# Row scales on a diagonal in one tensor product, late squares grouped, down blocks summed in every second unit

**Trace summary.** How to read it: one execution, slowest core, us unless ns; L and a number is a source line. 1 busy time by engine, 2 the same in 40 slices (tenths; PEclk the granted TensorE clock), 3 DMA queues, 4 the chain that set the end, 5 groups by cost and what they waited for, 6 DMA issues and landing times.

```text
span 1004.7 us, 11823 instructions; the slowest of 8 cores (1000.5 to 1004.7 us)
## 1 busy us (share of the span) xinstructions
PE 974.6 (97%) x4552; PEld 801.8 (80%) x4552; DVE 659.9 (66%) x591; ACT 480.9 (48%) x617; POOL 324.6 (32%) x265
## 2 busy tenths in 40 slices
PE   4999999999999999999999999999999999999996
PEld 3778888888888888878888888888877788877885
DVE  3899767867866655664565426775373578569885
ACT  5763333334333333353446224644464576468773
POOL 0388869779764544402000000552000002010000
PEclk9999999999999999999999999999999999999999
DMA  8546668577634224368985427534552299999940
GB/s 258 202 158 240 212 249 304 202 269 290 213 116 158 90 68 140 135 191 260 319 284 190 168 91 244 188 106 100 180 193 84 77 279 287 313 343 324 356 158 21
DMA packets 55352, 202.37 MB, mean 201 GB/s; under 512 B 5248, under 2 KB 5760, under 8 KB 45440
## 3 DMA queue, kind: packets, MB, share of 16 engines
q1 hardware_dynamic: 53712, 196.37, 57.8%
q10 hardware_dynamic: 1584, 5.24, 2.5%
HBM read 160.70 MB, written 40.89 MB: 201 GB/s over the span
## 4 chain that ended last, share of the span: by engine, by line
PE 86%; ACT 4%; DVE 3%; POOL 3%; DMA 2%; issue 1%; SPq 0%; ACTq 0%; POOLq 0%; DVEq 0%
PE ps L1642 27%; PE ps L1643 27%; PE ps L1644 27%; PE ps L1874 1%; DMA b_raw<-in_x_t 1%; ACT square_out L768 1%; DMA ring_def<-in_w_in_q 1%; PE ps L1893 1%; DVE spread L1278 1%; ACT rights L811 1%; PE ps L1885 1%; DVE ring_def_r L1187 1%; POOL sums L617 1%; ACT b_raw L808 1%; POOL rstd L618 0%
## 5 line engine op out<-in xcount | busy, mean ns | idle before, releaser
L1642 PE MATMUL ps<-rights,left_ring 128*128 128x512 f32 x624 | 245.2, 393 | 14.3 <-DVE rights L1222 13.6
L1644 PE MATMUL ps<-rights,left_ring 128*128 128x512 f32 x624 | 244.2, 391 | 0.0
L1643 PE MATMUL ps<-rights,left_ring 128*128 128x512 f32 x624 | 244.1, 391 | 0.0
L1642 PEld LDWEIGHTS ps<-rights,left_ring 128*128 128x128 f32 x624 | 118.1, 189 | 40.0 <-issue 15.2
L1643 PEld LDWEIGHTS ps<-rights,left_ring 128*128 128x128 f32 x624 | 118.0, 189 | 25.1 <-issue 0.5
L1644 PEld LDWEIGHTS ps<-rights,left_ring 128*128 128x128 f32 x624 | 117.8, 189 | 24.4
L1251 DVE TENSOR_TENSOR left_ring<-block_sums,left_ring 128x512 fp32r<-128x512 f32 x80 | 83.5, 1051 | 16.9 <-ACT left_ring L835 16.8
L1251 DVE TENSOR_TENSOR left_ring<-unit_raw,left_ring 128x512 fp32r<-128x512 f32 x60 | 76.1, 1269 | 22.9 <-ACT left_ring L835 22.9
L835 ACT ACTIVATE left_ring<-unit_raw 128x512 fp32r<-128x512 f32 x60 | 37.3, 630 | 101.2 <-PE ps L1644 60.3
L647 POOL TENSOR_TENSOR block_sums<-unit_raw 128x512 f32<-128x512 f32 x40 | 59.3, 1482 | 45.1 <-DVE left_ring L1251 45.1
L835 ACT ACTIVATE left_ring<-block_sums 128x512 fp32r<-128x512 f32 x80 | 49.9, 625 | 32.0 <-PE ps L1644 32.0
(11 more groups left out here) (424 smaller groups left out, 2257.6 us busy)
## 6 DMA issues: line engine op xcount, KB each, us to landing
ring_def<-down_steps SPq DMA_DIRECT2D x25, 512.0 KB, 8.8
unit_raw<-in_ffn_w_gate SPq DMA_DIRECT2D x22, 512.0 KB, 7.2
unit_raw<-in_ffn_w_up SPq DMA_DIRECT2D x22, 512.0 KB, 7.2
down_raw<-in_ffn_w_down SPq DMA_DIRECT2D x11, 1024.0 KB, 5.9
down_steps<-down_sums SPq DMA_DIRECT2D x11, 1024.0 KB, 5.8
down_steps<-hid_sums SPq DMA_DIRECT2D x11, 768.0 KB, 6.2
ring_def<-in_ffn_w_gate_up SPq DMA_DIRECT2D x7, 1024.0 KB, 14.6
ring_gh<-down_steps SPq DMA_DIRECT2D x12, 512.0 KB, 7.4
```

Of the source, the lines that this page charges most:

```text
L1642: pe.matmul(dst, lh, rh, start=first, stop=False, skip_group_check=read_on_the_way)
L1643: pe.matmul(dst, lh, rl, start=False, stop=False, skip_group_check=read_on_the_way)
L1644: return pe.matmul(dst, ll, rh, start=False, stop=last, skip_group_check=read_on_the_way)
```

**Timings so far.**

| | before |
|---|---|
| time, median of 3 | 1005.22 us |
| time of the profiled execution | 1006.41 us |
| its span on the slowest core | 1004.7 us |
| spans of the 8 cores | 1000.5 to 1004.7 us |
| TensorE matmul busy | 974.6 us (97%) |
| VectorE busy | 659.9 us (66%) |
| ScalarE busy | 480.9 us (48%) |
| GpSimd busy | 324.6 us (32%) |
| granted TensorE clock, mean by core | 0.995 to 0.998 |
| chain that ended last, by engine | PE 86%, ACT 4%, DVE 3%, POOL 3%, DMA 2%, issue 1% |

**Computes.**

```python
def rmsnorm(x, g):
    return x * rsqrt(mean(x * x, axis=-1) + EPS) * g
def swiglu(x, w_gate, w_up, w_down):
    return (silu(x @ w_gate) * (x @ w_up)) @ w_down

h = h + 0.5 * rmsnorm(swiglu(rmsnorm(h, ffn1_pre_g), ...), ffn1_post_g)
h = h + rmsnorm(concat(sgu(...), stick_breaking_attention(...)) @ w_out, mix_post_g)
h = h + rmsnorm(cross_attention(rmsnorm(h, xa_pre_g), rmsnorm(mem, mem_norm_g)), xa_post_g)
h = h + 0.5 * rmsnorm(swiglu(rmsnorm(h, ffn2_pre_g), ...), ffn2_post_g)
out = rmsnorm(h, final_norm_g)
```

**Patch.** The four operations that put scales on a diagonal become one product of the identity and the scales, both read with a stride of zero. ScalarE does the squares of tiles 4 to 7 together, ahead of `row_copied(0)`, and makes t1 and t4 later; VectorE makes t4's sum and the splits of t1 and t4 later, and two of unit 1's left splits earlier. The down blocks are loaded, summed and stored at units 2, 3, 4, 6, 8, ... 20 instead of 2, 3, 4, 5, ... 12. In the second feed-forward the splits of the stream are placed anew among the operations on the hidden block.

```diff
+        SUMMED_AT = [2, 3] + list(range(4, UNITS - 1, 2))
...
-                if u - 3 < CHUNKS:
-                    rights_store(u - 3)
-                if u - 2 < CHUNKS:
-                    raw_load(u - 2)
+                if u - 1 in SUMMED_AT:
+                    rights_store(SUMMED_AT.index(u - 1))
+                if u in SUMMED_AT:
+                    raw_load(SUMMED_AT.index(u))
...
-                if u - 2 < CHUNKS:
+                if u in SUMMED_AT:
                     for s in range(4):
-                        down_sum(u - 2, s)
+                        down_sum(SUMMED_AT.index(u), s)
...  # ScalarE
             t_hi("t2", t_raw("t2"))
-            t_hi("t1", t_raw("t1"), -1.0)
-            for t in range(4, 6):
+            for t in range(4, NT):
                 x_square(t)
             row_copied(0)
-            for t in range(6, NT):
-                x_square(t)
+            t_hi("t1", t_raw("t1"), -1.0)
             for q in range(2):
                 next_left_hi(q)
-            act.wait_ge(norm0["t_raw"], 3)
-            t_hi("t4", t_raw("t4"))
...
             next_left_hi(4)
+            act.wait_ge(norm0["t_raw"], 3)
+            t_hi("t4", t_raw("t4"))
...
-            for n in range(N_GU[1], N_DOWN[0] + 1):
+            for n in range(N_GU[1], N_DOWN[0]):
                 next_hi(n)
...
-                for n in range(ahead + 3 * j, min(ahead + 3 * j + 2, len(stream))):
+                for n in range(ahead + 3 * j, min(ahead + 3 * j + 2, len(stream))) if j else (N_DOWN[0],):
                     next_hi(n)
...
-                for n in range(ahead + 3 * j + 2, min(ahead + 3 * j + 3, len(stream))):
+                for n in range(ahead + 3 * j + 2 * (j > 0), min(ahead + 3 * j + 3, len(stream))):
                     next_hi(n)
...  # VectorE
+            for n in range(2):
+                first_left_lo(1, n)
             minus_t1_raw()
-            for n in range(4):
+            for n in range(2, 4):
                 first_left_lo(1, n)
...
-            dve.wait_ge(norm0["t_raw"], 2)
-            dve.tensor_tensor(t_raw("t4"), block_raw(2), t_raw("t2"), ALU.subtract).then_inc(norm0["t_raw"], 1)
-            dve.wait_ge(norm0["t_raw"], 3)
...
-                for j in range(4):
-                    t = 4 * half + j
-                    done = dve.tensor_scalar(diagonals[:, j * P:(j + 1) * P], ident[:, :], rstd[:, NT + t:NT + t + 1], None, ALU.mult)
-                done.then_inc(norm0["diagonals"], 1)
+                scales = rstd[:, NT + 4 * half:NT + 4 * half + 4]
+                dve.tensor_tensor(diagonals.rearrange("p (j c) -> p j c", c=P), ident[:, :].unsqueeze(1).to_broadcast([P, 4, P]),
+                                  scales.unsqueeze(2).to_broadcast([P, 4, P]), ALU.mult).then_inc(norm0["diagonals"], 1)
...
             diagonal(0)
+            dve.wait_ge(norm0["t_raw"], 2)
+            dve.tensor_tensor(t_raw("t4"), block_raw(2), t_raw("t2"), ALU.subtract).then_inc(norm0["t_raw"], 1)
             t_lo("t2", 1, t_raw("t2"))
-            t_lo("t1", 2, t_raw("t1"), -1.0)
             first_scaled(0)
             diagonal(1)
+            t_lo("t1", 2, t_raw("t1"), -1.0)
             for q in range(2):
                 next_left_lo(q)
-            t_lo("t4", 3, t_raw("t4"))
...
-            t_lo("t3", 4, b22_raw[:, :, :])
+            t_lo("t3", 3, b22_raw[:, :, :])
             next_left_lo(4)
+            dve.wait_ge(norm0["t_raw"], 3)
+            t_lo("t4", 4, t_raw("t4"))
...
-            ahead = N_DOWN[0] + 1
...
-                block_ahead = range(ahead + 3 * j, min(ahead + 3 * j + 3, len(stream)))
-                for n in block_ahead[:1] if j else (N_DOWN[0],):
-                    next_lo(n)
+                if j < CHUNKS - 1:
+                    next_lo(N_DOWN[j])
...
-                for n in block_ahead[1:] if j else block_ahead:
+                for n in (N_GU[j + 2], N_GU[j + 2] + 1) if j + 2 < CHUNKS else (N_DOWN[-1],) if j == CHUNKS - 2 else ():
                     next_lo(n)
...  # TensorE
-            T_NUMBER = {6: 1, 5: 2, 4: 3, 7: 4}
+            T_NUMBER = {6: 1, 5: 2, 7: 3, 4: 4}
```

More of the change, by code:

```diff
@@ L196, in build @@
         NUMBER = {p: q for q, p in enumerate(products)}
+        SUMMED_AT = [2, 3] + list(range(4, UNITS - 1, 2))
+        assert len(SUMMED_AT) == CHUNKS
         def left_slot(q):
```

**Outcome.** The edit hardly moved the run time (-0.42%).

| | before | after |
|---|---|---|
| time, median of 5 | 1005.22 us | 1000.99 us (1000.64 to 1001.41) |
| ratio, 95% interval | | 0.9958 (0.9945 to 0.997) |
| time of the profiled execution | 1006.41 us | 1000.64 us |
| spans of the 8 cores | 1000.5 to 1004.7 us | 996.4 to 998.9 us |
| VectorE busy, slowest core | 659.9 us | 643.8 us |

The change takes 4.2 us off.

The account below looks back on a forecast made before the run. TensorE was taken to bound the kernel, busy for 974.6 of 1004.7 us. Gap 2.1, clock 1.3 and second feed-forward 1.2 us sum to 4.6 us of 1005.2, giving 1000.6 us, between 998.8 and 1003.6.

Parts of the forecast that it names:

- the two places: The spreads of the row scales (2.1 us for the gap, 1.3 us for the clock) and the second feed-forward (1.2 us).
- The gap before the second spread goes: At the row-scale spreads, TensorE's 2.09 us wait for the second diagonal goes, as that diagonal comes earlier: 2.1 us.
- One product takes 0.7 to 1.8 us, both times: Each diagonal, written in 5.12 and 2.91 us before, becomes one 128x512 product; about 5 us of VectorE go.
- The clock gives back 1.3 us: After the second diagonal, about eight matmuls start 0.43 us apart instead of 0.23 at a lower granted clock; 1.3 us counted.
- VectorE keeps up behind the spreads: From 44 to 80 us VectorE has no free microsecond; the t1 and t4 splits were not expected too late.
- the way to the other side: Late t1 and t4 splits, and last down sums holding up step blocks near 436 us: about 1008 us; slower 0.04.
- The second feed-forward gives 1.2 us: Before the gate product, two VectorE blocks instead of three bring it 2.2 us earlier; TensorE's 1.22 us wait goes.
- The down sums in every second unit give nothing: TensorE has no gap from 80 to 436 us, so this moves DMA and GpSimd work and gives nothing.

**Why the prediction was right in time and wrong in parts.**

The forecast was 1000.6 us, from 4.6 us of gain; measured were 1000.99 us and 4.2 us. The direction, the time and the two places were right. The steps, one by one:

**The gap before the second spread goes (forecast 2.1 us).** Right: on the mean of the cores the time between the spreads fell from 8.68 to 6.36 us. The cause is narrower than forecast. The four scalings of 128x128 took 2.91 us for the second diagonal, the one product of 128x512 takes 0.69 us: by the rows two of the four took about 1.3 us each beside GpSimd's sums of blocks and ended with them, and the one product starts before or with these sums and is not held. With the product as the only change the gap was closed (6.44 us); with all of the change but the product 0.4 to 2.1 us of it stayed on seven of eight cores and the kernel took 1002.08 us. That the late squares come together ahead of the first spread was not needed: with the old order of the first stage and all else changed the kernel took 1000.73 us.

**One product takes 0.7 to 1.8 us, both times.** Wrong for the first diagonal, which took 5.03 us as one product and 5.12 us as four. It starts 0.1 us after GpSimd's subtraction of 128x2048, which takes 4.61 us, and ends 0.5 us after it. So the two diagonals gave VectorE back about 2.3 us, where 5 were counted.

**The clock gives back 1.3 us.** Mis-sized. The granted clock did rise, from 0.93 to 1.00 between 40 and 64 us on the five cores where it had fallen. But those cores took 8.0 us from the second spread to the first product where the cores at full clock took 7.3 us: 0.7 us, not 1.3, and over the eight cores 0.4 us. The cores at full clock waited 0.71 us there for `hid_out`, a wait that the slower matmuls of the other five had hidden. The stretch from the second spread to the first product fell by 1.23 us all the same, because this wait went too on most cores, and that is the work of the new order: with the old order put back it stayed, and the stretch took 7.29 us.

**VectorE keeps up behind the spreads (named as the way to the other side).** It did not quite. In the first seven products TensorE lost 2.05 us (19.08 to 21.13), in new waits of up to 1.36 us for ScalarE's copy of the first product and about 0.67 us for `gate_act`. With t4's copy moved out of ScalarE's way the first wait went and 1.4 us of waits for VectorE stood in its place, and the kernel took 1001.02 us: VectorE is busy without a break there, and the order of the work on it is a trade. The order that the change brings wins 1.6 us ahead of the first product and loses 2.0 us behind it.

**The second feed-forward gives 1.2 us.** Right in mechanism, mis-sized: the stage fell from 92.33 to 90.19 us. The wait of 1.22 us for the second gate product went as forecast, since two splits of 2.28 us stand before it now and not three. Another of about 0.5 us before the first turn went too, since ScalarE's copy of the first down block no longer stands before the first gate; I had read the move on VectorE and not that on ScalarE. Each of the two waits cost about 0.2 us more than the idle time shown, since TensorE's matmuls overlap (0.39 us long, 0.23 us apart): 1.41 and 0.74 us, which is the whole loss. That part alone brought the kernel to 1002.84 us from 1005.55 us.

**The down sums in every second unit give nothing.** This is the step that failed. It was argued from TensorE having no gap between 80 and 436 us before. That is true, and says only that the loads were just in time for a TensorE that came 2 us later. With the merged product as the only change, ScalarE waited up to 7.88 us for a unit's block, reached its copy too late, and TensorE lost up to 2.2 us on the slowest core: the kernel took 1004.62 us beside 1005.55, and the closed gap of 2.2 us brought 0.9 us (interval of the ratio 0.9981 to 1.0003). With the whole change but the sums in every unit it took 1002.45 us, beside 1000.73 us on the same chip for the kernel with the sums spread and the old order of the first stage (1001.17 to 1002.96 against 1000.29 to 1001.00 us). The loads were late because SyncE issues them in order, behind the stores of the down sums, which wait for GpSimd: on one core one block was issued at 196.10 us with the sums in every unit and at 184.23 us with the sums spread. The spread sums do not make a stage shorter; they let the gain of an earlier stage get through.

So the main cause of the 4.2 us: about half is the merged second diagonal, 0.69 us in place of 2.91 (2.3 us between the spreads), and about half is the second feed-forward, where fewer splits and copies stand before the first two gate products (2.1 us); the spread down sums keep the first half from being lost again. The 4.6 us came close by luck, because errors cancelled. The start won 0.87 us up to the first spread, which was not counted, and 1.23 us from the second spread to the first product, where 1.3 us was; the second feed-forward gave 0.9 us more than forecast; and the seven products and those behind them took 2.2 us back, where nothing was set down.

By the Trainium skill (VectorE: DVE Perf Modes, "The perf-mode tier table") a float32 `tensor_tensor` of 2048 elements runs at 1x in 2293 ns and a `tensor_scalar` at 2x. The trace agrees for the first, 2.28 us. A quarter of the page's figure, an estimate for the 512 elements of the product, is 0.57 us, and the trace has 0.67 to 0.70 us; free of GpSimd a scaling of 128 elements took 0.27 to 0.28 us, so four of them need no more than 1.1 us.

**What to carry to other kernels.**

An engine without gaps in a stage tells that its feeders are in time, not that they have slack: before counting a gain of an earlier stage in full, look how long the other engines wait there for DMA, here up to 46 us on one core for unit blocks, and what stands before these loads in the queue that issues them. When a wait names an engine, look whether the next engine has any free time; if it has none, the wait only changes its name, as when ScalarE's copy of t4 was moved and the wait went from ScalarE to VectorE. And when starts differ by core by up to 4 us, compare distances between the same instructions and not spans.

**What the runs showed of the hardware.**

A VectorE operation that starts just after a long one of GpSimd can take as long as that: the product of 128x512 took 4.97 to 5.04 us behind the start of a subtraction of 4.61 us, and 0.67 to 0.70 us as the second diagonal; four scalings took 5.12 us, of which one took 4.53 us, where the median one took 0.28 us. GpSimd's timeline on core 0 of after has the subtraction where VectorE's diagonal (from 40.58, 5.03 us on that core) lies:

```profile
39.44 1.03 POOL L657 TENSOR_TENSOR rstd<-sums,half_pow 128x4 f32<-128x4 f32 x1
40.44 4.61 POOL L662 TENSOR_TENSOR b_raw<-b_raw 128x2048 f32<-128x2048 f32 x1
```

The Trainium skill (GPSIMD Engine Reference, "Specifications") has GpSimd share its SBUF interfaces with VectorE, with contention for instructions with two SBUF inputs or in a 2-port mode; both forms of the diagonal show it here. That moving the subtraction would free the first diagonal was not tried.

The second diagonal shows what starting first is worth. In the kernel before (core 0) the four scalings start at 54.26, 54.46, 55.69 and 55.89 us and take 0.29, 1.31, 0.27 and 1.28 us. The two long ones start 0.1 us after a sum of GpSimd and end 0.1 us after it; the two short ones start before one:

```profile
54.36 1.33 POOL L647 TENSOR_TENSOR block_sums<-unit_raw 128x512 f32<-128x512 f32 x1
55.76 1.32 POOL L647 TENSOR_TENSOR block_sums<-block_sums,unit_raw 128x512 f32<-128x512 f32 x1
```

The one product starts 0.1 us before the first of these sums (52.30 against 52.41 us on core 0 with the product as the only change) or together with it (51.13 us on core 0 of after). It takes 0.67 to 0.70 us, and now GpSimd's sum is the longer one: 1.72 to 1.84 us in place of 1.33. That each holds the other up is read from these starts and ends; no run moved GpSimd's operations.

It also went the other way: GpSimd's power of 128x4 took 1.02 to 1.03 us in some places and 2.94 us where VectorE was at a split of t2 (core 0 of after, from 47.95 us).
